# Delta-rule set-up on VectorE: write strength moved into the decay exponent, a group's matrix made in four operations, both key scalings moved from GpSimd to VectorE

**Trace summary.** The page is one execution under the profiler, slowest core; times in us unless marked ns, Lnnn a source line. Parts: engine busy times, 40 slices in busy tenths (PEclk is TensorE's granted clock), DMA queues, the critical chain, the costliest instruction groups (busy, mean ns, idle before and its releaser), DMA issues.

```text
span 2216.7 us, 29883 instructions
## 1 busy us (share of the span) xinstructions
PE 1916.5 (86%) x11988; PEld 1234.3 (56%) x11988; DVE 932.7 (42%) x1869; ACT 748.0 (34%) x1615; POOL 411.7 (19%) x467
## 2 busy tenths in 40 slices
PE   4987998897999988997969988978977888879898
PEld 2654443353555543774646544467476476577486
DVE  1677554012333364334655411562552551542542
ACT  2552444301222224213524531333432532433421
POOL 0002676600000000000004420024033042051000
PEclk8997999998999999998979999978978988989999
DMA  8010000111000233342020021010200100102132
GB/s 307 29 67 12 1 1 1 60 58 57 1 1 0 79 124 132 124 142 99 20 69 1 1 97 61 25 30 4 53 3 14 51 3 26 39 3 87 55 109 91
DMA packets 61579, 118.43 MB, mean 53 GB/s; under 512 B 5192, under 2 KB 28012, under 8 KB 61313
## 3 DMA queue, kind: packets, MB, share of 16 engines
q1 hardware_dynamic: 40321, 57.60, 8.1%
q0 software_dynamic: 8640, 33.75, 4.4%
q10 hardware_dynamic: 12480, 25.17, 3.1%
HBM read 96.47 MB, written 19.96 MB: 53 GB/s over the span
## 4 chain that ended last, share of the span: by engine, by line
PE 61%; issue 10%; POOL 6%; DVE 6%; PEld 4%; DMA 4%; ACT 4%; DVEq 2%; POOLq 1%; PEldq 1%; ACTq 0%; SPq 0%
PE ps L532 9%; PE ps L1038 6%; PE ps L1095 6%; PEld ps L1853 4%; PE ps L1422 3%; PE ps L1447 3%; PE ps L904 3%; PE ps L1262 3%; PE ps L1264 3%; PE ps L1263 3%; PE ps L866 2%; PE ps L889 2%; DVE work L935 2%; POOL work L840 2%; PE ps L890 1%
## 5 line engine op out<-in xcount | busy, mean ns | idle before, releaser
L840 POOL TENSOR_TENSOR work<-gg,work 128x512 f32<-128x512 f32 (+3 forms) x208 | 227.3, 1114 | 212.7 <-ACT gg L1003 171.5
L935 DVE TENSOR_REDUCE work<-ps 128x1 f32<-128x512 f32 (+2 forms) x272 | 145.1, 562 | 124.0 <-PE ps L866 122.4
L1853 PE MATMUL ps<-hT,wring 128*128 128x512 f32 (+1 forms) x576 | 189.7, 492 | 8.0 <-SPq L2226 5.6
L532 PE MATMUL ps<-wring,hT 128*128 128x512 f32 (+2 forms) x576 | 193.7, 495 | 0.0
L1003 ACT ACTIVATE gg<-ps 128x512 f32<-128x512 f32 (+3 forms) x256 | 128.7, 517 | 147.1 <-PE ps L890 84.9
L532 PEld LDWEIGHTS ps<-wring,hT 128*128 128x128 f32 x576 | 109.4, 193 | 79.0 <-issue 70.8
L1853 PEld LDWEIGHTS ps<-hT,wring 128*128 128x128 f32 x576 | 95.6, 192 | 103.4 <-issue 99.4
L2316 POOL DMA_DIRECT2D wring<-in_w_in_odd x17 | 16.2, 960 | 661.2 <-PEq L1855 220.3
L1038 PE MATMUL ps<-hT,wring 128*128 128x512 f32 (+1 forms) x384 | 130.3, 502 | 4.3 <-DVEq L184 4.3
L866 PE MATMUL ps<-kA,qA 128*128 128x128 f32 (+3 forms) x336 | 114.1, 374 | 18.1 <-DVE window_r L923 5.9
L1095 PE MATMUL ps<-wring,hT 128*128 128x512 f32 x288 | 125.8, 599 | 4.4 <-SPq L1641 2.5
(11 more groups left out here) (299 smaller groups left out, 3501.2 us busy)
## 6 DMA issues: line engine op xcount, KB each, us to landing
work<-in_w_mod ACTq DMA_DIRECT2D x10, 2048.0 KB, 13.2
work<-in_x_sample SPq DMA_DIRECT2D x16, 512.0 KB, 6.5
wring<-in_w_in_even POOLq DMA_DIRECT2D x4, 2048.0 KB, 9.1
out_y_sample<-work SPq DMA_DIRECT2D x16, 512.0 KB, 3.0
work<-out_y_sample SPq DMA_DIRECT2D x16, 512.0 KB, 5.0
wring<-in_w_in_odd POOLq DMA_DIRECT2D x3, 2048.0 KB, 8.9
wring<-in_w_in_odd POOLq DMA_DIRECT2D x12, 512.0 KB, 6.6
yA_gated<-work SPq DMA_DIRECT2D x8, 576.0 KB, 2.8
```

The source lines that it names most:

```text
L532: mm = pe.matmul(ps[:, 2 * (t % 2) + b, 0:n], hT[:, k, t * P:(t + 1) * P], w[:, k, :], start=(k == 0), stop=(k == KD - 1))
L840: mm = pool.tensor_tensor(to, pT[2 * (i % 2) + j][:, 0:(qb - qa) * P], to, ALU.add)
L935: v.tensor_reduce(dst, src, AX.X, ALU.max).then_inc(sm("mx_used"), 1)
L1853: mm = pe.matmul(ps[:, PROJ_BANK[n], 0:m], w[:, k, b * P:(b + 1) * P], hT[:, k, o:o + m], start=(k == 0), stop=(k == KD - 1))
```

**Starting point.**

| | us |
|---|---|
| median of 3 runs | 2218.61 (2210.66 to 2219.35) |
| the profiled execution | 2218.53 |
| its span in the profile | 2216.7 |
| head 1 (the second): preparation, 1552.3 to 1615.0 | 62.7 |
| head 1: set-up, 1615.0 to 1687.6 | 72.6 |
| head 1: scan, 1687.6 to 1711.0 | 23.4 |

**Task.**

```
gc = jnp.cumsum(chunk(g), axis=-1)
decay = jnp.exp(jnp.where(incl, gc[..., :, None] - gc[..., None, :], -jnp.inf))
kb = kc * bc[..., None]                       # bc: strength, sigmoid of a projection
t_mat = jnp.where(strict, jnp.einsum('bnhid,bnhjd->bnhij', kb, kc) * decay, 0.0)
rhs = jnp.concatenate([vc * bc[..., None], kb * jnp.exp(gc)[..., None]], axis=-1)
sol = triangular_solve(eye + t_mat, rhs, left_side=True, lower=True)   # -> u, w
att = jnp.einsum('bnhid,bnhjd->bnhij', qc, kc) * decay
q_dec = qc * jnp.exp(gc)[..., None]
k_dec = kc * jnp.exp(g_last[..., None] - gc)[..., None]
# per chunk, in order:
v_new = u_n - w_n @ s
o_n = qd_n @ s + att_n @ v_new
s = s * exp(gl_n) + kd_n.T @ v_new
```

**Modification.** The logarithm of the strength goes into the exponent of the decay: ScalarE makes Ln of (1 + exp(-b)), which is minus the logarithm of the strength, VectorE adds it to the running sum (`c_gb`, once for all heads), and L1965 subtracts `c_gb` instead of `c_gc`. Then `d_A` holds decay x strength; a group's T is the product of k k^T and `d_A`, in two operations that cover both directions and three chunks at once, and two more make the cross blocks, a new step "c" that has its own semaphore count and that "first" waits for. `c_er` is multiplied by the strength once, and the scan's copy no longer scales by it. Both key scalings go to VectorE: those for `d_K` as steps "d" at the ends of slots 4, 5 and 6, those for `s_kb` after the group's last "y". The matrix and cross steps of group 2 are both in slot 1; "a" of group 1 moves to slot 0. In the diff, eight leading spaces are cut, and "..." is a gap.

```diff
@@ -1719,7 +1719,7 @@
...
 c_w = er_.take(60)
-c_g, c_gc, c_beta, c_eg, c_er, c_nb, c_dec = (er_.take(N72) for _ in range(7))
+c_g, c_gc, c_beta, c_gb, c_eg, c_er, c_nb, c_dec = (er_.take(N72) for _ in range(8))
@@ -1799,6 +1799,8 @@
...
     act.wait_ge(sm("ab_pe"), 2)
+    z16 = c_z.rearrange("p (t n) -> p t n", n=16)
+    act.activation(z16[:, :, 0:8], z16[:, :, 8:16], ACT.Ln)
@@ -1829,6 +1831,12 @@
...
     v.tensor_scalar(c_nb, c_eg, -1.0, None, ALU.mult)
+    v.tensor_tensor(c_er, c_er, c_beta, ALU.mult)
+    z16 = c_z.rearrange("p (t n) -> p t n", n=16)
+    tih = lambda ap: ap.rearrange("p (t h) -> p t h", h=4)
+    for i in range(2):
+        v.scalar_tensor_tensor(tih(c_gb[:, 36 * i:36 * i + 36]), z16[:, :, 4 * i:4 * i + 4], BIG,
+                               tih(c_gc[:, 36 * i:36 * i + 36]), ALU.min, ALU.add)
@@ -1962,7 +1970,7 @@
...
             t = NG * g + a
-            mm = v.scalar_tensor_tensor(d_A[:, i, t, :], d_Q[:, i, t, :], col(c_gc, i, t, h), cst("causal", i, P), ALU.subtract, ALU.min)
+            mm = v.scalar_tensor_tensor(d_A[:, i, t, :], d_Q[:, i, t, :], col(c_gb, i, t, h), cst("causal", i, P), ALU.subtract, ALU.min)
@@ -2000,7 +2008,8 @@
...
 
-BESIDE = {0: [], 1: [("t", 2, 0), ("a", 1, 0)], 2: [("t", 2, 1)], 3: [("a", 2, 0)], 7: [("q", 0, 0)], 9: [("q", 1, 0)], 11: [("q", 2, 0)]}
+BESIDE = {0: [("a", 1, 0)], 1: [("t", 2, 0), ("c", 2, 0)], 3: [("a", 2, 0)], 4: [("d", 0, 0)], 5: [("d", 1, 0)], 6: [("d", 2, 0)],
+          7: [("q", 0, 0)], 9: [("q", 1, 0)], 11: [("q", 2, 0)]}
@@ -2008,7 +2017,7 @@
...
         yield "t", g, 0
-        yield "t", g, 1
+        yield "c", g, 0
@@ -2032,8 +2041,8 @@
...
 TK_AT = {x: n + 1 for n, x in enumerate(x for what, g, k in sys_steps() for x in (
-    [(g, 0), (g, 1)] if what == "t" and k == 1 else [(g, k + 1)] if what == "y" and k < LAST else []))}
-SETUP_AT = {x: n + 1 for n, x in enumerate((what, g) for what, g, k in sys_steps() if what == "a" or (what == "t" and k == 1))}
+    [(g, 0), (g, 1)] if what == "t" else [(g, k + 1)] if what == "y" and k < LAST else []))}
+SETUP_AT = {x: n + 1 for n, x in enumerate((what, g) for what, g, k in sys_steps() if what in ("t", "c", "a"))}
@@ -2056,6 +2065,7 @@
...
             pe.wait_ge(sm("s_Tk"), NTK * h + TK_AT[g, 0])
+            pe.wait_ge(sm("s_setup"), NSETUP * h + SETUP_AT["c", g])
@@ -2147,22 +2157,24 @@
...
         tiles = slice(t0, t0 + 3)
+        kk = ps[:, y_bank(g), 0:3 * P].rearrange("p (a n) -> p a n", n=P)
         if what == "t":
-            if k == 0:
-                v.wait_ge(sm("s_G_ps"), N + 1)
-                v.wait_ge(sm("s_E"), N + 1)
-            for u, (i, a) in enumerate(UNITS6):
-                if i != k:
-                    continue
-                t = t0 + a
-                for half in HALVES:
-                    v.scalar_tensor_tensor(ublock(s_T[g][half], u), ps[half, y_bank(g), a * P + half.start:a * P + half.stop], col(c_beta, i, t, h)[half],
-                                           d_A[half, i, t, half], ALU.mult, ALU.mult)
+            v.wait_ge(sm("s_G_ps"), N + 1)
+            v.wait_ge(sm("s_E"), N + 1)
+            for half in HALVES:
+                mm = v.tensor_tensor(units(s_T[g])[half], kk[half, :, half].unsqueeze(1).to_broadcast([CH, 2, 3, CH]),
+                                     d_A[half, :, tiles, half], ALU.mult)
+            mm.then_inc(sm("s_setup"), 1)
+        elif what == "c":
+            for i in range(2):
                 own, other = HALVES[i], HALVES[1 - i]
-                v.scalar_tensor_tensor(ublock(s_cross[g][own], a), ps[own, y_bank(g), a * P + other.start:a * P + other.stop], col(c_beta, i, t, h)[own],
-                                       d_A[own, i, t, other], ALU.mult, ALU.mult)
-            if k == 1:
-                v.drain().then_inc(sm("s_setup"), 1)
+                v.tensor_tensor(s_cross[g][own, :].rearrange("p (a n) -> p a n", n=CH), kk[own, :, other],
+                                d_A[own, i, tiles, other], ALU.mult)
+            v.drain().then_inc(sm("s_setup"), 1)
+        elif what == "d":
+            for i, a in UNITS6:
+                mm = v.tensor_scalar(d_K[:, i, t0 + a, :], d_k[:, t0 + a, :], col(c_er, i, t0 + a, h), None, ALU.mult)
+            mm.then_inc(sm("s_K"), 1)
@@ -2176,13 +2188,15 @@
...
                             ALU.add).then_inc(sm("s_R"), 1)
+            if k == LAST:
+                for u, (i, a) in enumerate(UNITS6):
+                    mm = v.tensor_scalar(s_kb[g][:, u * P:(u + 1) * P], d_k[:, t0 + a, :], col(c_nb, i, t0 + a, h), None, ALU.mult)
+                mm.then_inc(sm("s_kb"), 1)
...
     for what, g, k in sys_steps():
-        N = NG * h + g
-        t0 = NG * g
-        if what == "t" and k == 1:
+        if what == "t":
@@ -2192,15 +2206,6 @@
...
             k = k + 1
-        elif what == "y":
-            pool.wait_ge(sm("s_Y_ps"), NY * h + Y_AT[g, LAST])
-            for u, (i, a) in enumerate(UNITS6):
-                mm = pool.tensor_scalar(s_kb[g][:, u * P:(u + 1) * P], d_k[:, t0 + a, :], col(c_nb, i, t0 + a, h), None, ALU.mult)
-            mm.then_inc(sm("s_kb"), 1)
-            for i, a in UNITS6:
-                mm = pool.tensor_scalar(d_K[:, i, t0 + a, :], d_k[:, t0 + a, :], col(c_er, i, t0 + a, h), None, ALU.mult)
-            mm.then_inc(sm("s_K"), 1)
-            continue
@@ -2253,11 +2258,10 @@
...
         for i in range(2):
-            t, _, _ = step_of(i, n)
...
                 act.wait_ge(sm("d_o_ps"), 2 * (NST * h + n - 1) - 1 + i)
-            act.activation(d_vn[i][n % 2], ps[:, 3 * i, 0:P], ACT.Copy, scale=col(c_beta, i, t, h)).then_inc(sm("d_vn"), 1)
+            act.activation(d_vn[i][n % 2], ps[:, 3 * i, 0:P], ACT.Copy).then_inc(sm("d_vn"), 1)
```

**After the run.** Change in run time: -3.6%.

The changed kernel takes 2138.41 us in the median (2133.38 to 2138.68, 4 runs) against 2216.78 of the kernel before: 78.4 us less. The ratio, estimated over all the runs, is 0.9637 with a 95% interval of 0.9617 to 0.9657; the two medians alone give 0.9647. Forecast were 2141 us and a range of 2127 to 2172.

A forecast was written before the change was run, and what follows sets the result against it. Each head's set-up was taken as bound by TensorE only in its middle, elsewhere by waits for GpSimd and VectorE. 3.75 + 8.1 + 6.9 + 2.5 - 1.8 = 19.45 us a head, 77.8 for four: 2141 us, range 2127 to 2172.

The forecast's parts named there:

- A: Start of the set-up: GpSimd can start after two wide matrix products instead of 18 operations, 3.75 us sooner a head.
- B: Set-up up to the end of the y triple: 11.9 us instead of 20.0, 8.1 us gained a head.
- middle: The set-up's stretch bound by TensorE: stays 17.9 us unless VectorE holds up a sum.
- C: Set-up, level product of group 2: GpSimd's 7.4 us wait goes, 0.5 us of VectorE scalings uncovered; 6.9 us a head.
- D: Last stretch of the set-up, 13.5 us: TensorE's batches kept going at full clock, 2.5 us less a head.
- F: VectorE's scalings waiting for GpSimd's instructions: three meetings of 0.6 us, 1.8 us lost a head, bounds 0 and 5.
- The scan: Its copy without column scale: same instruction and time, 0; its full-clock start, set against the decay terms' cost, also 0.
- rival 4: Set-up and scan: no meetings with GpSimd, scan starting at full clock; 3 us a head more gained, 2129 us; chance 8%.
- The gate stage: Decay terms, once: 0.25 to 0.9 us on the path, perhaps a second table load of 1.28 us; put at 0.
- Rival 1: Set-up: TensorE stays at half clock, costing 6.7 us a head, 2168 us; chance 13%.
- Rival 2: Set-up: VectorE becomes the bound, scalings waiting for GpSimd; 6 to 8 us a head, 2165 to 2173 us; 10%, 2% slower.
- Rival 3: Set-up matrix: the broadcast product takes 1.1 us each, costing 2.7 us a head, 2152 us; chance 10%.

The follow-up runs named there:

- experiment 1: The changed kernel with both key scalings left on GpSimd behind a group's last y, as before: 2165.29 us, ratio 0.9779 to the kernel before.
- Experiment 2: The kernel before with only the key scalings moved to VectorE, the matrix still in 18 operations: 2176.52 us, ratio 0.983.
- Experiment 4: The changed kernel with each key scaling done twice on VectorE, a drain between the two sixes: 2151.01 us, ratio 0.97 to the kernel before.
- experiment 7: The changed kernel again, unaltered, on the chip of the later runs: 2138.03 us, ratio 0.964 to the kernel before.
- experiment 3: The changed kernel with the strength's Ln moved earlier, beside the decay's Ln where its table is loaded: 2133.11 us, ratio 0.963 to the kernel before.

**Why the prediction was right, point by point.**

| step, head 1 | forecast | measured |
|---|---|---|
| A: start of "first" sooner | 3.75 | 10.07 - 6.41 = 3.66 |
| B: up to the y triple | 8.1 | 20.04 - 12.14 = 7.9 |
| middle | 17.9 | 17.96 |
| C: GpSimd's wait less kb(1) | 6.9 | 11.1 - 4.7 = 6.4 |
| D: tail at full clock | 2.5 | 13.5 - 10.6 = 2.9 |
| F: meetings with GpSimd | -1.8 | 0 in the middle, about 0.6 in C |
| sum | 19.45 | 20.85 |

The mechanism held in steps A to D, and experiments 1 and 2 show its two causes apart. The set-ups gave 80.7 us where 77.8 were forecast. What lies outside them did not come as forecast: the scans gave 8.6 us and the start of the first head took 6.5, where both sides had been put at 0, with plus 3 and minus 5 as ends. Both passed their ends and nearly cancel, so that the total came within 2 us of the forecast (79.8 of the span, 77.8 forecast) is in part luck.

*F, the meetings.* They happen: in head 1 the six scalings of d(0) and of d(2) take 2.24 us and those of d(1) 1.25, and single ones reach 899 ns where 275 is usual.

```profile
1617.96 2.24 DVE L2176 TENSOR_SCALAR work<-work 128x128 f32<-128x128 f32 x6
1620.12 0.55 DVE L2189 TENSOR_TENSOR work<-ps,con 128x384 f32<-128x384 f32 x1
1620.59 1.25 DVE L2176 TENSOR_SCALAR work<-work 128x128 f32<-128x128 f32 x6
```

But the sum behind d(0) ended at 1620.67, and the first matmul of TensorE's third zx, which needs it, starts at 1620.78 without a wait, behind four batches: the slack of four batches took the meeting in, with 0.1 us to spare. I had charged each meeting above a slack of 0.4 us, with a scaling at 0.27 us; the spacing is 0.2 us (1.25 for six). Experiment 4 uses that slack up. (By its own terms F was 1.6 and not 1.8: a meeting of 0.8 less the slack of 0.4 is 0.4 for d(0) and d(2), not 0.6.)

The Trainium skill states, in *SBUF — State Buffer* ("SBUF: two separate sides"), that VectorE and GpSimd share a port pair as an exclusive lock, held for a whole instruction. The trace agrees: the first two scalings of d(0) take 636 and 897 ns and end at 1618.60 and 1619.42, each 0.08 us behind a product of GpSimd. Not every scaling of a block waits: it is two in each of d(0) and d(2) and one in kb(1), in all heads, 20 of 144. What that cost depended on what stood behind it: nothing before a sum with 2.8 us to go, and in C most of TensorE's 0.81 us, as kb(1) takes 1.86 us and not 1.25.

*The scan*, put at 0, gained 2.2 us a head. Two parts: the copy without its column scale is faster, and the scan starts at full clock.

```profile
L2264 ACT ACTIVATE work<-ps 128x128 f32<-128x128 f32 x72 | 19.8, 277 | 61.7 <-PE ps L2244 58.5 <-PE ps L2240 3.2
```

It was 367 ns before. Experiment 2, which keeps the scaled copy and starts at full clock (1.00 in the scan's row of its stretches), has a scan of 23.71 us: 23.71 - 23.17, 0.5 us, are the copy, and 25.28 - 23.71 = 1.6 us the clock. "The same instruction and time" was the wrong step there; the clock's share stood only in rival 4, at 1.2 us. That the clock's share comes from the waits that were removed is not shown: experiment 1 keeps GpSimd's wait and has it in three heads of four, and experiment 7 lacks it in its last head.

*The gate stage*, also put at 0, shows 6.5 us in the start of the first head. 1.6 us is scatter of the stages before (ScalarE's last copy there starts at 1371.80 and not at 1370.20) and 1.57 the table load with the Ln. The rest is L352, 2.2 us, which goes by its clock and not by the edit, and L280, 1.1 us, which stays open (experiment 3). Only the 1.57 us are shown to be the change's: the same kernel in experiment 7 has its first head at 1388.08, 1.0 us sooner than the kernel before.

Rival 1 (half clock) did not come: from "first" on the granted clock is 1.00 in heads 0 to 2 and 0.96 in head 3. Rival 2 did not come: 20 of 144 scalings waited, and even twelve scalings in each block (experiment 4) cost 4 us a head. Its working was too dear as well: with six scalings at 1.7 us and 0.4 to spare, 3.6 us are 1.5 over the slack and 6.4 are 4.3, not 2 and 5. Rival 3: the product was 554 ns and not 1.1 us. Rival 4 came in its two parts, the meetings hidden and the scan at full clock, and the table load and the late start stood against it.

**What to carry to other kernels.**

Look for what one engine's last task in a group holds up in the next group: here 24 operations that nobody needed yet stood in GpSimd's queue before the one that TensorE waited for. Before placing work beside a chain on a busy engine, count from the trace how long the next consumer still has; place it behind the result that is needed soonest. And where a wait on TensorE had let the clock fall, its removal can pay in what follows it too: the tail lost 2.9 us beside the 6.4 of the wait. Count on this only where a run shows it, as the clock of the scans and of L352 differed between runs of the same code.

**What the runs showed of the hardware that I had not expected.**

A ScalarE copy of 128x128 from PSUM costs 277 ns without a scale operand and 367 ns with one read per partition: 90 ns for the column operand. And an Exp behind an Ln caused a second 1.28 us table load, so the table that the Ln had loaded did not serve the Exp. Yet both functions run without a further load in all four heads: there the kernel loads a table for the two by name ahead of the first head (`preload_act_table_set(EXP_LN)`, L2386). Such a call ahead of L1803 was not tried.
